# A group of the next head's keys and values in two half-height calls instead of one full-height call

## The diff under test

A group is made at half height, in two calls. The first, in the place of the old one, runs the keys' matmuls on rows 0 to 63 and the values' on rows 64 to 127; the second, after the next scores, runs the keys' on rows 64 to 127 and the values' on rows 0 to 63, adding to the same PSUM banks. Two new semaphores let the second wait for the first. ScalarE's eviction of the keys moves one exponential later; VectorE's eviction of the values keeps its place.

```diff
--- before.py
+++ after.py
@@ -299,6 +299,7 @@
     d_qx, d_kx = sem("d_qx"), sem("d_kx")
     p_s, p_exp, p_pv, p_acc, p_sa, p_v1a, p_v1b, p_v2a = [sem("p_" + n) for n in ("s", "exp", "pv", "acc", "sa", "v1a", "v1b", "v2a")]
     p_tot = sem("p_tot")
+    k_h1, w_h1 = sem("k_h1"), sem("w_h1")
     p_oc, p_sum, p_ln, p_inv, p_o = [sem("p_" + n) for n in ("oc", "sum", "ln", "inv", "o")]
     e_qa, e_qab, e_s, e_sc, e_p, e_sum, e_ssum, e_inv = [sem("e_" + n) for n in ("qa", "qab", "s", "sc", "p", "sum", "ssum", "inv")]
     e_tr, e_ct, e_pv, e_oc, e_o, e_done = [sem("e_" + n) for n in ("tr", "ct", "pv", "oc", "o", "done")]
@@ -754,16 +755,37 @@
             e.matmul(PB[5], lhsT=VV[LO, ks], rhs=Pb[n % NP][LO, 512:1024], start=False, stop=last, skip_group_check=True).then_inc(p_v2a, 1)
             e.matmul(PB[4], lhsT=VV[HI, ks], rhs=Pb[n % NP][HI, 0:512], start=False, stop=last, skip_group_check=True).then_inc(p_pv, 1)
 
-        def next_kv(h, g):
+
+        def next_kv_1(h, g):
             gs = slice(g * 512, (g + 1) * 512)
             b = pair_of("kv", h, g)
             turn_free(e, "kv", h, g)
-            chain(e, PB[b], [(wkv[:, c, h * 128:(h + 1) * 128], kvnT[:, c, gs]) for c in range(2)]).then_inc(k_mm, 1)
             inst = None
-            for j in range(4):
-                kk = slice(g * 512 + j * 128, g * 512 + (j + 1) * 128)
-                inst = chain(e, PB[b + 1][:, j * 128:(j + 1) * 128], [(kvnT[:, c, kk], wkv[:, c, 1024 + h * 128:1152 + h * 128]) for c in range(2)])
-            inst.then_inc(w_mm, 1)
+            for c in range(2):
+                inst = e.matmul(PB[b], lhsT=wkv[LO, c, h * 128:(h + 1) * 128], rhs=kvnT[LO, c, gs], start=(c == 0), stop=False, skip_group_check=True)
+                if c == 1:
+                    inst.then_inc(k_h1, 1)
+                for j in (0, 1) if c == 0 else (2, 3):
+                    kk = slice(g * 512 + j * 128, g * 512 + (j + 1) * 128)
+                    for cc in range(2):
+                        inst = e.matmul(PB[b + 1][:, j * 128:(j + 1) * 128], lhsT=kvnT[HI, cc, kk], rhs=wkv[HI, cc, 1024 + h * 128:1152 + h * 128], start=(j == 0 and cc == 0), stop=False, skip_group_check=True)
+            inst.then_inc(w_h1, 1)
+
+        def next_kv_2(h, g):
+            gs = slice(g * 512, (g + 1) * 512)
+            b = pair_of("kv", h, g)
+            e.wait_ge(k_h1, 16 * (h - 1) + g + 1)
+            e.wait_ge(w_h1, 16 * (h - 1) + g + 1)
+            inst = None
+            for c in range(2):
+                for j in (0, 1) if c == 0 else (2, 3):
+                    kk = slice(g * 512 + j * 128, g * 512 + (j + 1) * 128)
+                    for cc in range(2):
+                        inst = e.matmul(PB[b + 1][:, j * 128:(j + 1) * 128], lhsT=kvnT[LO, cc, kk], rhs=wkv[LO, cc, 1024 + h * 128:1152 + h * 128], start=False, stop=(cc == 1), skip_group_check=True)
+                if c == 1:
+                    inst.then_inc(w_mm, 1)
+                inst = e.matmul(PB[b], lhsT=wkv[HI, c, h * 128:(h + 1) * 128], rhs=kvnT[HI, c, gs], start=False, stop=(c == 1), skip_group_check=True)
+            inst.then_inc(k_mm, 1)
 
         def sums(b):
 
@@ -780,6 +802,8 @@
             more = n + 2 < 64 * NBLK
             if more:
                 scores(n + 2)
+            if gen_at(n - 2):
+                next_kv_2(*gen_at(n - 2))
             if n > 0:
                 values_1(n - 2)
                 values_1(n - 1)
@@ -789,7 +813,7 @@
                 values_2(n - 2)
                 values_2(n - 1)
             if gen_at(n):
-                next_kv(*gen_at(n))
+                next_kv_1(*gen_at(n))
             if sum_at(n) is not None:
                 sums(sum_at(n))
         for n in (64 * NBLK - 2, 64 * NBLK - 1):
@@ -1138,8 +1162,8 @@
             act(Pb[n % NP], psum[:, pb * 512:(pb + 2) * 512], AF.Exp, scale=rstdk[:, kt * 8 + h:kt * 8 + h + 1]).then_inc(p_exp, 1)
             if b > 0 and kt == 2:
                 take_out(b - 1)
-            if gen_at(n - 3):
-                hh, g = gen_at(n - 3)
+            if gen_at(n - 4):
+                hh, g = gen_at(n - 4)
                 e.wait_ge(k_mm, 16 * hh + g + 1)
                 act(KT[:, g * 512:(g + 1) * 512], PB[pair_of("kv", hh, g)], AF.Identity).then_inc(k_ev, 1)
             if sum_at(n - 3) is not None:
```

## The program it belongs to

```python
kv = (rms_norm(c_kv, kv_norm_g) @ w_ukv).reshape(B, S, N_HEADS, QK_NOPE + V_DIM)
k_nope, v = kv[..., :QK_NOPE], kv[..., QK_NOPE:]
...
s = jnp.einsum('bqhd,bkhd->bhqk', q_blk, k).astype(jnp.float32) * scale
p = jax.nn.softmax(s, axis=-1).astype(v.dtype)
return jnp.einsum('bhqk,bkhd->bqhd', p, v)
```

## Where the time went without the edit

| what | before |
|---|---|
| median of three runs | 2850.68 us |
| the profiled execution, its own time | 2845.76 us |
| its span (slowest core) | 2844.2 us |
| spans of the 8 cores | 2826.5 to 2844.2 us |
| TensorE busy (PE) | 2538.7 us, 89% |
| VectorE busy (DVE) | 1961.5 us, 69% |
| ScalarE busy (ACT) | 1701.4 us, 60% |
| from 1000 to 1700 us, in the attention: PE, DVE, ACT busy | 681.55, 665.06, 635.65 us of 700 |
| eviction of a value group (line 1468) | 112 times, median 0.685 us |

### One profiled run, no edit

One profiled execution on the slowest core, in us unless ns is written; L12 is line 12 of the kernel. 1 busy time (PEld: TensorE's weight loads), 2 busy tenths in 40 slices (PEclk: granted clock), 3 DMA queues, 4 the chain that ended last, 5 costly groups with the idle time before them and its releaser, 6 DMA issues.

```text
span 2844.2 us, 57123 instructions; the slowest of 8 cores (2826.5 to 2844.2 us)
## 1 busy us (share of the span) xinstructions
PE 2538.7 (89%) x18781; PEld 1199.6 (42%) x18781; DVE 1961.5 (69%) x1768; ACT 1701.4 (60%) x1923; POOL 400.5 (14%) x356
## 2 busy tenths in 40 slices
PE   4888668999999999999999999279799989989989
PEld 1443225444444444444444444034344434444434
DVE  4443477999999999999999989355211257734971
ACT  4555465899989899998989989122111124412430
POOL 1110140000000000000000000323323123422430
PEclk9999899999999999999999999589899999999999
DMA  9651021000000000000000021320533334564645
GB/s 202 123 115 38 19 57 45 3 16 15 15 15 13 16 13 16 13 15 16 12 16 13 17 48 25 118 41 1 89 30 32 50 76 60 70 113 85 74 67 119
DMA packets 134133, 136.75 MB, mean 48 GB/s; under 512 B 42720, under 2 KB 105312, under 8 KB 133472
## 3 DMA queue, kind: packets, MB, share of 16 engines
q0 software_dynamic: 91200, 69.51, 17.9%
q1 hardware_dynamic: 42656, 63.59, 8.1%
HBM read 161.67 MB, written 8.39 MB: 60 GB/s over the span
## 4 chain that ended last, share of the span: by engine, by line
PE 70%; DVE 10%; DMA 6%; ACT 6%; issue 6%; POOL 2%; DVEq 0%; ACTq 0%; SPq 0%; POOLq 0%
PE psum L321 31%; PE psum L727 7%; PE psum L745 6%; PE psum L731 6%; PE psum L729 6%; DVE big L1252 6%; ACT big L980 6%; PE psum L754 6%; PE psum L971 5%; DVE big L1243 3%; DMA big<-big 2%; DMA big<-wup 2%; POOL big L1655 1%; DMA big<-xq 1%; DMA big<-wA 1%
## 5 line engine op out<-in xcount | busy, mean ns | idle before, releaser
L980 ACT ACTIVATE big<-psum,big 128x1024 bf16<-128x1024 f32 (+2 forms) x1171 | 1245.2, 1100 | 416.6 <-PE psum L321 311.4
L321 PE MATMUL psum<-big 128*128 128x512 bf16 (+4 forms) x6777 | 1193.0, 329 | 232.8 <-ACT big L980 76.3
L1252 DVE TENSOR_TENSOR big<-big 128x2048 f32<-128x2048 bf16 (+5 forms) x589 | 1239.1, 2108 | 75.2 <-ACT big L980 32.8
L321 PEld LDWEIGHTS psum<-big 128*128 128x128 bf16 x6777 | 540.2, 99 | 861.9 <-issue 373.9
L980 ACT ACTIVATE big<-psum 128x512 bf16<-128x512 f32 (+5 forms) x506 | 309.8, 642 | 456.4 <-PE psum L321 407.8
L1243 DVE SCALAR_TENSOR_TENSOR big<-psum,big 128x1023 f32<-128x1023 f32 (+6 forms) x438 | 354.3, 835 | 121.6 <-PE psum L321 75.5
L727 PE MATMUL psum<-big 64*128 64x512 bf16 x1024 | 386.6, 378 | 21.9 <-DVE big L1468 9.4
L728 PE MATMUL psum<-big 64*128 64x512 bf16 x1024 | 388.3, 379 | 0.0
L732 PE MATMUL psum<-big 64*128 64x512 bf16 x1024 | 385.9, 377 | 0.0
L730 PE MATMUL psum<-big 64*128 64x512 bf16 x1024 | 385.9, 377 | 0.0
L731 PE MATMUL psum<-big 64*128 64x512 bf16 x1024 | 385.7, 377 | 0.0
(11 more groups left out here) (88 smaller groups left out, 1716.7 us busy)
## 6 DMA issues: line engine op xcount, KB each, us to landing
big<-wup POOLq DMA_DIRECT2D x44, 512.0 KB, 5.9
big<-big SPq DMA_DIRECT2D x288, 64.0 KB, 2.0
big<-xkv POOLq DMA_DIRECT2D x16, 1024.0 KB, 8.9
big<-xq SPq DMA_DIRECT2D x8, 2048.0 KB, 12.2
big<-wdn POOLq DMA_DIRECT2D x16, 704.0 KB, 8.5
big<-big SPq DMA_DIRECT2D x80, 128.0 KB, 2.3
out<-big SPq DMA_DIRECT2D x16, 512.0 KB, 7.7
big<-wC POOLq DMA_DIRECT2D x8, 512.0 KB, 17.1
```

The costliest lines, as they stand in the source:

```text
L321: inst = e.matmul(out, lhsT=l, rhs=rh, start=(i == 0), stop=(i == len(pairs) - 1))
L980: return e.activation(out=out, in_=in_, func=func, **kw)
L1252: return e.tensor_tensor(out=out, in0=in0, in1=in1, op=op)
```

## Forecast, written ahead of the run

VectorE was taken to bound the attention, with TensorE close under it; of TensorE's 27 us saving most would become waiting, leaving about 4 us from shorter VectorE gaps at block ends. Forecast 2846 us, range 2826 to 2872.

## On the chip

New time over old: 1.0052, so slower.

The changed kernel is slower by half a per cent: 1.0052 of the kernel before, 95% interval 1.0032 to 1.0071, that is 0.0052 x 2848 = 15 us. The median over all its runs, 2969.4 us, holds executions in which one die ran at a lower clock, which the ratio leaves out (the others took 2858.08 to 2865.75 us); in the profiled execution these are cores 0 to 3, so what follows of the changed kernel is read from cores 4 to 7.

What follows compares the result with a forecast made beforehand.

Steps and rivals of the forecast that it cites:

- VectorE sets the pace in the attention: Attention: seven additions and two evictions fill VectorE for 17.58 us per 14 key tiles, leaving no gap there to win.
- A group at half height costs 0.86 us against 1.10: TensorE, each group: four half-height pairs at 0.216 us if both halves stay filled; 0.24 us less, 27 us over 112 groups.
- The way to the other side: Short value matmuls cost 0.11 us each, a group 1.7 us, ending near 2900 us; slower by over 0.5% had chance 0.22.
- The key eviction moves one exponential later and still ends about when the value eviction does: ScalarE, after each group: the keys' eviction comes one exponential later, ending about with VectorE's value eviction; no cost was given.
- the 0.3 us by which the prediction had it under VectorE: Attention before the change: TensorE needs 17.3 us for 14 tiles and two groups, 0.3 us under VectorE's time.
- VectorE's value eviction should mostly not wait for the values' later completion: Each group: values complete some 0.6 us later, but their eviction starts 1.35 us after the group's end before the change.
- The gaps of VectorE at block ends would shrink, by about 4 us: Ends of query blocks: cheaper groups can only shorten VectorE's few gaps there, put at 4 us.

## Review

### Why the prediction was wrong

The main cause: the change moved ScalarE's eviction of the keys behind one more exponential, and the scores that reuse the group's banks can't start before that eviction ends. With that one line put back and everything else of the change kept, the kernel took 0.9996 of the time before (0.9974 to 1.0018) instead of 1.0052; with that one line alone put into the kernel before, it took 1.026 (1.017 to 1.035). There the whole full-height group, 0.99 us, stands ahead of the scores that feed that exponential, in the changed kernel only a first call of 0.43 us; so the scores that wait start 3.97 us after the group's first matmul there, and 3.40 us here.

In what follows, the 13 blocks are the query blocks from the second to the fourteenth, in all of which groups are made, and the times are from profiled executions, one of each kernel.

- **VectorE sets the pace in the attention.** This held: 17.58 us for 14 key tiles with two groups before and after. It is why a group cheaper by 0.23 us, 26 us over 112 groups, brings next to nothing even where it loses nothing: with the key eviction in its old place the 13 blocks went from 1073.6 us (mean of the cores) to 1070.6. The Trainium skill's page "TensorEngine Tiling (Array Packing)", section "PSUM Bottleneck", says that tiling speeds up TensorE and not the evacuation of PSUM, which may then become the bottleneck; the trace agrees, since the scores then wait 14.6 us for VectorE's value evictions, where it was 9.4 before. Most of VectorE's time goes to its additions, though, and not to evictions.
- **A group at half height costs 0.86 us against 1.10.** This held: 0.43 and 0.44 us for the two calls, short value matmuls with their loads included. The way to the other side that the prediction named, 0.11 us for each short matmul and thus 2900 us, did not come about: the eight of them fit into the 0.43 us of a call. With both calls in the place of the old full-height one and the key eviction in its old place the kernel took 0.9992 of the time before (0.9982 to 1.0002), so half height by itself costs nothing that can be measured.
- **The key eviction moves one exponential later and still ends about when the value eviction does.** This is the step that failed: the sum gave the move no cost. The two evictions do end close together in the run of groups (1246.33 and 1246.21 us around one group). But the prediction did not ask what stands ahead of the key eviction: an exponential whose scores stand between the two calls. Around that group TensorE ran without a gap, and still the exponential waited 0.40 us for those scores; so no greater lead of TensorE could have brought the eviction nearer to the group's first matmul than the 3.15 us after which it ended. The scores behind it started at 3.40 us where 3.04 would be free, and in none of the 112 groups on that core sooner. These 0.36 us a group are more than the 0.23 us that half height brings. With them TensorE needs 14 x 1.08 + 2 x (0.87 + 0.36) = 17.58 us for 14 tiles and two groups, an estimate from the rows: the 0.3 us by which the prediction had it under VectorE are gone, and TensorE gains no lead. It comes out after the starts of query blocks, as idle time of VectorE: 1.6 us more for exponentials and 4.3 us for value groups on core 4. The 13 blocks took 8 us more.
- **VectorE's value eviction should mostly not wait for the values' later completion.** This held in the main: it waited in 12 of 112 groups, 4.6 us on one core. The later completion is not the cause of even these: with the key eviction alone put back it waited in none, while the values still came behind the next scores.
- **The gaps of VectorE at block ends would shrink, by about 4 us.** With the late key eviction they grew; with it put back the 13 blocks shrank by 3.0 us. The 4 us were set without a working from rows, so that they came near is in part luck.
- **Not seen at all: the end of the last group.** The block in which the last group is made, the fifteenth, took 91.3 us in place of 85.7 (means). The scores there wait for the last copy of keys, 1.0 to 2.9 us before the change and 3.9 to 6.5 us after it (cores 4 to 7). The copy runs beside the next stage's load of eight times 512 KB, which starts when the last group is made. With that load held back until the copy has landed, the block took 84.7 us on all cores, and in the kernel before, with its load held back, 83.8 to 84.0 us. So of the 15 us, 5.6 us lie here by the traces; the times with the load held back, 1.0038 (1.0021 to 1.0055), are too near to 1.0052 to show it by themselves. That load and copy collide is shown. Why the collision costs more after the change is shown in part: with the key eviction put back alone the block took 88.0 us, so by the means 3.3 of the 5.6 us go with its later place. With the later eviction the load has a head start of 0.9 us, but the copy itself became longer on two of four cores only.

In the profiles, the kernel with the eviction in its old place thus wins 3.0 us in the 13 blocks and loses 2.3 us in the fifteenth (88.0 against 85.7, means). That agrees with the 0.9996, whose interval is too wide to show a gain of that size.

### What to carry to other kernels

When work on one engine is split around other work, ask what each buffer's eviction now stands behind in the evicting engine's order: if that engine must first do something fed by the work in the middle, the buffer's release depends on it. A buffer in a ring is paid for until its last reader is done, so an eviction off the critical path can take back a saving on it. And when the last use of a stage moves, look at which transfers were keyed to it: they may now run ahead of a small one that the critical path needs.

### What the runs showed of the hardware

- Short half-height matmuls ran beside a long one without loss in this kernel: four of 128 columns on one half of the rows beside one of 512 columns on the other took 0.215 us, weight loads included (a call of two such sets took 0.43 us), no more than a pair of 512 columns (0.216 us).
- A copy of 64 KB, which lands in 2.0 us in the median, took 6.7 to 10.7 us beside GpSimd's load of eight times 512 KB (cores 4 to 7, before and after the change).
- The stall behind that copy cost twice: after 6.46 us without a matmul on core 5 of the changed kernel, the granted clock of TensorE was 0.50 from 1713 to 1717 us, its lower level of 1.2 GHz, where it had been 1.00 from 1690 to 1706 us. Pairs of matmuls came every 0.43 us instead of 0.216; for some ten such pairs this is about 2 us, an estimate.
- VectorE's addition of 128 x 2048 elements in f32 took 2.29 us in every kernel. The Trainium skill's page "VectorE: DVE Perf Modes", section "The TRN2 errata — SBUF-src ops pay a fixed extra latency per instruction", gives 2291 ns for an f32 addition of that size; the trace agrees, though one operand here is bf16.
